# Sums of squares in two short-format products, and delta output sums one tile later

### Which function is being tuned?

```python
a_out = chunked_band_attention(...)                 # 8 heads of 64
a_out = rms_norm(a_out, attn_out_norm_g[l])         # over all 512 columns of a token
o = gated_delta_rule(...)                           # 4 heads of 128
o = rms_norm(o, dn_out_norm_g[l]) * jax.nn.silu(z)  # over the 128 columns of a head
x = x + einsum('bse,ed->bsd', concatenate([a_out, o]), w_out[l])

# gated_delta_rule, per head and chunk:
v_new = u_n - w_n @ S
o     = qd_n @ S + intra_n @ v_new
S     = S * exp(gl_n) + kd_n.T @ v_new
```

### Which lines change?

- The sums of squares become two float32r products each: one of the rounded squares, one of the rest. This holds for `dn_pe_osum` (2 instructions in place of one float32 product) and `att_sum` (4 in place of 2).
- For the delta outputs ScalarE squares the same PSUM bank twice, once into a float32r tile and once into float32, and VectorE subtracts (`dn_dve_lo`). For attention ScalarE copies the summed squares into float32r and VectorE subtracts (`att_sum_lo`).
- `dn_pe_osum(m-1)` leaves the end of step m. `dn_pe_osum(m-2)` stands after `dn_pe_new(m-1)` instead, and waits for `dn_dve_lo(m-2)`. All that follows from the sums (`dn_act_scale`, `dn_dve_of`, `dn_dve_mixed`) is a tile later too.
- ScalarE copies the new values of tile 1 ahead of the Exp of attention's sums. `att_acc(2)` moves ahead of `dn_u_copy` in step 1.
- In the output projection two token tiles rather than three run for every k before the third, and `dn_pe_osum(6)` comes after `dn_pe_new(7)`.

```diff
             def dn_act_square(act, m):
                 act.wait_ge(S["out_mm"], m + 1)
                 ge(act, S["osum"], m)
+                act.activation(OSQP[:, 0, :, :], heads(dn_out_bank(m)), ACT.Square).then_inc(S["osq"], 1)
+                ge(act, S["olo"], m)
                 act.activation(OSQ[:, :, :], heads(dn_out_bank(m)), ACT.Square).then_inc(S["osq"], 1)
...
                 dn_act_new(act, 0)
+                act.wait_ge(A["acc"], 3)
+                act.activation(ASQP[:, 0, :], ASQ[:, 0, :], ACT.Copy).then_inc(A["split"], 1)
                 dn_act_square(act, 0)
                 act.wait_ge(A["sums"], 1)
                 for th in range(2):
                     act.activation(ARS[...], ps[:, 4 + 3 * th, :], ACT.Ln, ...)
-                act.wait_ge(A["ln"], 2)
+                dn_act_new(act, 1)
+                act.wait_ge(A["root"], 2)
                 act.activation(ARS, ARS, ACT.Exp, scale=-0.5)
-                for m in range(1, NT):
-                    if m > 1:
+                for m in range(2, NT):
+                    if m > 2:
                         dn_act_new(act, m - 1)
-                        dn_act_square(act, m - 1)
-                    dn_act_scale(act, m - 1)
+                    dn_act_scale(act, m - 2)
+                    dn_act_square(act, m - 1)
                     if m in (5, 6):
...
                 dn_act_new(act, NT - 1)
+                dn_act_scale(act, NT - 2)
                 dn_act_square(act, NT - 1)
                 dn_act_scale(act, NT - 1)
...
+            def dn_dve_lo(dve, m):
+                dve.wait_ge(S["osq"], 2 * m + 2)
+                dve.tensor_tensor(OSQP[:, 1, :, :], OSQ[:, :, :], OSQP[:, 0, :, :].bitcast(F32), ALU.subtract).then_inc(S["olo"], 1)
...
+            def att_sum_lo(dve):
+                dve.wait_ge(A["split"], 1)
+                dve.tensor_tensor(ASQP[:, 1, :], ASQ[:, 0, :], ASQP[:, 0, :].bitcast(F32), ALU.subtract).then_inc(A["split"], 1)
...
                 for c in range(2):
                     dn_t_add(dve, m, c)
-                if m >= 2:
-                    dn_dve_of(dve, m - 2)
+                if m == 1:
+                    att_acc(dve, 2)
+                else:
+                    dn_dve_lo(dve, m - 2)
+                if m >= 3:
+                    dn_dve_of(dve, m - 3)
                 for c in range(2):
                     dn_u_copy(dve, m, c)
                     dn_masked(dve, m, 1, c)
-                if m >= 2:
-                    dn_dve_mixed(dve, m - 2)
-                else:
-                    att_acc(dve, 2)
+                if m == 1:
+                    att_sum_lo(dve)
+                if m >= 3:
+                    dn_dve_mixed(dve, m - 3)
                 dn_dve_st(dve, m - 1)
...
                 dn_dve_r(dve, NT - 1)
+                dn_dve_lo(dve, NT - 2)
+                dn_dve_of(dve, NT - 3)
+                dn_dve_mixed(dve, NT - 3)
                 dn_dve_of(dve, NT - 2)
                 dn_dve_mixed(dve, NT - 2)
+                dn_dve_lo(dve, NT - 1)
                 dn_dve_of(dve, NT - 1)
...
             def dn_pe_osum(pe, m):
-                pe.wait_ge(S["osq"], m + 1)
+                pe.wait_ge(S["olo"], m + 1)
...
-                pe.matmul(ps[:, osum_bank(m), :], ones_r[:, :].bitcast(F32), flat(OSQ[:, :, :]), start=True, stop=True)
+                for part in range(2):
+                    mm = pe.matmul(ps[:, osum_bank(m), :], ones_r[:, :], flat(OSQP[:, part, :, :]), start=(part == 0), stop=(part == 1))
...
             def att_sum(pe):
-                pe.wait_ge(A["acc"], 3)
+                pe.wait_ge(A["split"], 2)
                 for th in range(2):
-                    mm = pe.matmul(ps[:, 4 + 3 * th, :], ones_r[:, :].bitcast(F32), ASQ[...], start=True, stop=True)
+                    for part in range(2):
+                        mm = pe.matmul(ps[:, 4 + 3 * th, :], ones_r[:, :], ASQP[:, part, ...], start=(part == 0), stop=(part == 1))
...
                 dn_pe_new(pe, m - 1)
+                if m >= 2:
+                    dn_pe_osum(pe, m - 2)
                 for c in range(2):
                     dn_pe_turn(pe, m, c)
                     dn_pe_p(pe, m, 1, c)
...
                 if m == 1:
                     att_sum(pe)
-                dn_pe_osum(pe, m - 1)
...
                 for k in range(4):
-                    for t in range(3):
-                        if k == 0 and t == 2:
+                    for t in range(2):
+                        if k == 0 and t == 1:
                             dn_pe_new(pe, last)
-                            pe.wait_ge(S["oln"], NT - 1)
-                            pe.wait_ge(S["of"], NT - 1)
+                            dn_pe_osum(pe, last - 1)
                         out_pe(pe, k, t)
                     if k == 0:
                         dn_pe_out(pe, last)
                     if k == 1:
                         dn_pe_osum(pe, last)
+                pe.wait_ge(S["oln"], NT - 1)
+                pe.wait_ge(S["of"], NT - 1)
+                for k in range(4):
+                    out_pe(pe, k, 2)
                 pe.wait_ge(S["oln"], NT)
```

More of the change, by code:

```diff
@@ L217, in hymba_block @@
         dn_ring = ["KD", "NL", "UT", "IN", "KN", "TT"]
-        dn_layout = ([("pad_dn", [P, 7 * T + 4 * P], F32)] + [(n, [P, NHD, P], F32) for n in dn_one]
+        dn_layout = ([("pad_dn", [P, 6 * T + 4 * P], F32), ("OSQP", [P, 2, NHD, P], F32R)] + [(n, [P, NHD, P], F32) for n in dn_one]
                      + [(n, [P, 2, NHD, P], F32) for n in dn_ring])
@@ L231, in hymba_block @@
         PT, SX = att
-        PP, VNEW, OSQ, ORS, STATE = dna[1:6]
-        KD, NL, UT, IN, KN, TT = dna[6:]
+        OSQP, PP, VNEW, OSQ, ORS, STATE = dna[1:7]
+        KD, NL, UT, IN, KN, TT = dna[7:]
         WO = outs[0]
@@ L237, in hymba_block @@
         UVD = ffn2[1]
-        (proj_l, late_l, mix_l, sq_l, pre_l, inv_l, uv_l, wx_l, hb1_l, rawu_l, xr_l) = overlapped(
+        (proj_l, late_l, mix_l, sq_l, asq_l, pre_l, inv_l, uv_l, wx_l, hb1_l, rawu_l, xr_l) = overlapped(
             [("PROJ", [P, NPROJ, T], F32)],
@@ L243, in hymba_block @@
             [("pad_sq", [P, V0, T], F32), ("SQS", [P, 2, T], F32R)],
+            [("pad_asq", [P, V0 + 2, T], F32), ("ASQP", [P, 2, T], F32R)],
             [("pad_pre", [P, K0 + 1, T], F32), ("GR", [P, 2, NHD, P], F32), ("BR", [P, 2, NHD, P], F32),
@@ L259, in hymba_block @@
         SQS = sq_l[1]
+        ASQP = asq_l[1]
         GR, BR, DD = pre_l[1:4]
@@ L280, in hymba_block @@
         SQ, RS, GT, VT = (PROJ[:, j, :] for j in (26, 27, 24, 25))
-        ASQ, ARS = PROJ[:, V0:V0 + 2, :], PROJ[:, V0 + 2, :]
+        ASQ, ARS = PROJ[:, V0:V0 + 2, :], PROJ[:, V0 + 1, :]
         ps = ctx.enter_context(nc.psum_tensor("ps", [P, 8, HALF], F32))
@@ L290, in hymba_block @@
         ext_in, ext_filled, ext_out = sem("ext_in"), sem("ext_filled"), sem("ext_out")
-        gain_ffn_in = sem("gain_ffn_in")
         bias_in = [sem(f"bias_in{pair}") for pair in range(NPAIR)]
@@ L428, in hymba_block @@
              ("room", "acc", "gt_turned", "masked", "scores", "biased", "prob", "turned", "pt0", "pt1", "pv", "inv", "scaled", "ao",
-              "sq", "sums", "ln", "rs", "mix")}
+              "sq", "split", "sums", "root", "mix")}
         G = {n: sem("gate_" + n) for n in ("in", "act", "dve", "cum", "back", "zero")}
@@ L436, in hymba_block @@
               "pre_out", "keys_out", "block_out", "solve", "ks_mm", "r",
-              "new_mm", "new", "out_mm", "kv_mm", "st", "osq", "osum", "oln", "ors", "of", "mixed")}
+              "new_mm", "new", "out_mm", "kv_mm", "st", "osq", "olo", "osum", "oln", "ors", "of", "mixed")}
         rows_in = [sem("dn_rows_in0"), sem("dn_rows_in1")]
@@ L1340, in _ @@
                     act.activation(ARS[:, th * HALF:(th + 1) * HALF], ps[:, 4 + 3 * th, :], ACT.Ln, bias=eps_col[:, :],
-                                   scale=1.0 / HALF).then_inc(A["ln"], 1)
-                act.wait_ge(A["ln"], 2)
-                act.activation(ARS, ARS, ACT.Exp, scale=-0.5).then_inc(A["rs"], 1)
-                for m in range(1, NT):
-                    if m > 1:
+                                   scale=1.0 / HALF).then_inc(A["root"], 1)
+                dn_act_new(act, 1)
+                act.wait_ge(A["root"], 2)
+                act.activation(ARS, ARS, ACT.Exp, scale=-0.5).then_inc(A["root"], 1)
+                for m in range(2, NT):
+                    if m > 2:
                         dn_act_new(act, m - 1)
-                        dn_act_square(act, m - 1)
-                    dn_act_scale(act, m - 1)
+                    dn_act_scale(act, m - 2)
+                    dn_act_square(act, m - 1)
                     if m in (5, 6):
@@ L1357, in _ @@
                 act.wait_ge(S["mixed"], NT)
-                act.dma_start(gain_ffn_bc[:, :], gain_ffn.partition_broadcast(P)).then_inc(gain_ffn_in, 16)
+                act.dma_start(gain_ffn_bc[:, :], gain_ffn.partition_broadcast(P)).then_inc(small_in, 16)
```

(24 more changed lines are left out.)

### What did one profiled run look like?

How to read it: one execution, slowest core, us unless ns; L and a number is a source line. 1 busy time by engine, 2 the same in 40 slices (tenths; PEclk the granted TensorE clock), 3 DMA queues, 4 the chain that set the end, 5 groups by cost and what they waited for, 6 DMA issues and landing times.

```text
span 1281.6 us, 18251 instructions
## 1 busy us (share of the span) xinstructions
PE 1265.0 (99%) x6908; PEld 1060.4 (83%) x6908; DVE 751.1 (59%) x1035; ACT 581.4 (45%) x932; POOL 760.1 (59%) x515
## 2 busy tenths in 40 slices
PE   8999999999999999999999999999999999999998
PEld 7888888888878888988887888888888888888887
DVE  5566656846926765743687665665644566435452
ACT  6587655652136765642453332323333324544441
POOL 4354577764426572143158996889778875654541
PEclk9999999999999999999999999999999999999999
DMA  4711354531134014542212454443344427985663
GB/s 184 259 55 35 96 154 139 147 91 50 39 82 160 3 50 144 182 169 99 83 50 89 166 221 189 161 159 127 134 175 189 189 109 268 319 289 182 202 194 147
DMA packets 83951, 185.12 MB, mean 144 GB/s; under 512 B 20937, under 2 KB 33297, under 8 KB 76825
## 3 DMA queue, kind: packets, MB, share of 16 engines
q1 hardware_dynamic: 78144, 180.22, 41.2%
q10 hardware_dynamic: 5720, 3.74, 1.0%
HBM read 129.58 MB, written 56.98 MB: 146 GB/s over the span
## 4 chain that ended last, share of the span: by engine, by line
PE 91%; DVE 3%; ACT 2%; POOL 2%; issue 1%; DMA 0%; ACTq 0%; DVEq 0%; POOLq 0%
PE ps L2254 29%; PE ps L391 24%; PE ps L2279 16%; PE ps L414 7%; PE ps L2071 2%; PE ps L2105 2%; PE ps L2093 1%; PE ps L2051 1%; PE ps L2034 1%; DVE SX L1832 1%; PE ps L376 1%; POOL WR L857 1%; PE ps L2136 1%; PE ps L2164 1%; PE ps L2152 1%
## 5 line engine op out<-in xcount | busy, mean ns | idle before, releaser
L391 PE MATMUL ps<-HT,SPLIT 128*128 128x512 f32 (+1 forms) x1392 | 317.5, 385 | 0.0
L391 PEld LDWEIGHTS ps<-HT,SPLIT 128*128 128x128 f32 x1392 | 252.6, 188 | 49.3
L2279 PE MATMUL ps<-S,HI 128*128 128x512 f32 x616 | 189.6, 389 | 0.0
L1036 POOL TENSOR_TENSOR S<-RAB,S 128x512 fp32r<-128x512 f32 x77 | 107.3, 1398 | 91.7 <-ACT S L1207 91.4
L2279 PEld LDWEIGHTS ps<-S,HI 128*128 128x128 f32 x616 | 115.6, 188 | 23.9
L2254 PE MATMUL ps<-S,WR 128*128 128x512 f32 x516 | 120.5, 389 | 0.0
L2279 PE MATMUL ps<-S,LO 128*128 128x512 f32 x308 | 119.8, 389 | 0.0
L1710 DVE TENSOR_TENSOR LO<-RAB,HI 128x512 fp32r<-128x512 f32 x77 | 64.4, 844 | 92.7 <-ACT HI L1204 92.6
L2254 PE MATMUL ps<-HI,WR 128*128 128x512 f32 x360 | 114.7, 389 | 0.0
L2254 PEld LDWEIGHTS ps<-S,WR 128*128 128x128 f32 x516 | 96.8, 188 | 20.3 <-POOL WR L857 0.2
L2254 PE MATMUL ps<-HI,WX 128*128 128x512 f32 x344 | 112.6, 389 | 0.6 <-ACT UV L1172 0.6
(11 more groups left out here) (285 smaller groups left out, 2563.5 us busy)
## 6 DMA issues: line engine op xcount, KB each, us to landing
hidden<-HB SPq DMA_DIRECT2D x11, 1792.0 KB, 6.6
RAB<-hidden SPq DMA_DIRECT2D x77, 256.0 KB, 3.1
RAW<-units SPq DMA_DIRECT2D x36, 512.0 KB, 3.9
RAWG<-w_gate SPq DMA_DIRECT2D x11, 1024.0 KB, 10.7
RAWU<-w_up SPq DMA_DIRECT2D x11, 1024.0 KB, 4.9
RAWD<-w_down SPq DMA_DIRECT2D x11, 1024.0 KB, 8.8
down_t<-RAWD SPq DMA_DIRECT2D x11, 1024.0 KB, 3.9
RAB<-down_t SPq DMA_DIRECT2D x44, 256.0 KB, 3.6
```

The costliest lines, as they stand in the source:

```text
L391: mm = pe.matmul(ps[:, bank + a // HALF, a % HALF:a % HALF + width], w, right[other][:, k, a:a + width], start=(k == order[0] and part == ...
L1036: pool.tensor_tensor(down_b(q, 1), RAB[:, q % RAWS, 1, :], down_b(q, 0).bitcast(F32), ALU.subtract).then_inc(R["b_lo"], 1)
L2279: mm = pe.matmul(ps[:, bank + t, :], down_a(q, part)[:, t * P:(t + 1) * P], down_b(q, other), start=(p == 0 and i in (1, 6, 5, 7) and part ...
```

### What were the times without the change?

| what | value |
|---|---|
| median of 3 runs | 1284.33 us (1282.11 to 1285.46) |
| span of the profiled execution | 1281.6 us |
| TensorE busy | 1265.0 us, 99% of the span |
| VectorE, ScalarE, GpSimd busy | 751.1, 581.4, 760.1 us |
| delta steps, first P0 to the last state product | 479 to 550 us |
| output projection | 551 to about 620 us |

### Faster or slower?

The edit hardly moved the run time (+0.36%).

The changed kernel takes 1287.47 us in the median of 9 runs, the kernel before 1283.92. The ratio is 1.0036, with a 95% interval of 1.0025 to 1.0047. A second timing, among the experiments, gave 1.0027 (1.0017 to 1.0037). It is slower by about a third of a percent, inside the range, and in the direction of the predicted sum (+2.2), which was too small. The profiled execution has a span of 1283.2 us and a time of 1285.32.

What follows compares the result with a forecast made beforehand. TensorE, busy 99% of the span, was taken to bound the kernel, with P0 waiting for `dn_u_add` each step. Terms -3.2 - 1.4 + 3.9 + 2.1 + 0.75 = +2.2 us gave 1286.5 on the median; range 1281.0 to 1291.5.

Steps and rivals of the forecast that it cites:

- start, P0 of step 2: From step 1 into step 2: P0 waits for `dn_u_add` alone and starts at 489.0 instead of 492.16, -3.2 us.
- other stalls of steps 2 to 7: Delta steps 2 to 7: waits beyond six plain steps, behind ScalarE's copies, all vanish, -1.4 us.
- insertion behind the new values: Between `dn_pe_new` and turn: two short products and a wait for `dn_dve_lo` cost 0.65 us a step, 3.9 for six.
- GpSimd in steps 6 and 7: VectorE's subtraction waits for GpSimd's running lo operation, 0.44 us in step 6 and 1.65 in step 7; +2.1, bounds 0 to 4.4.
- the end: After `dn_pe_new(7)`: the last sums wait for squares, mixed product and subtraction, +0.75 us, bounds 0 and 1.2.
- clock falls in the delta steps: Rival: TensorE's clock falls to 1.2 GHz over the six steps, up to 1340 us; chance 0.03.
- What bounds a step: At P0 of each step: it waits for `dn_u_add` behind the state update, so the 0.96 us sums' product sits in a hole.
- 0.25 of wait: Ahead of the moved sums in each step: TensorE waits 0.25 us for `dn_dve_lo`, bounds 0 and 0.35.
- 0.05 back at P0: At P0 of each step: 0.05 us comes back, as 0.42 exceeds the 0.37 of a released P0.
- ScalarE's schedule: ScalarE after new: VNEW to 1.8 us, Ln to 3.75, Exp to 5.7, squares to 6.9, then hi copies.

Runs made afterwards that it cites:

- The swap of two calls on ScalarE: Changed kernel with ScalarE's squares issued ahead of the inverse root in steps 2 to 7: 1284.05 us, ratio 1.0005 of the kernel before.
- the three versions with the old place: Changed kernel's start with float32 delta sums back at the step's end, a tile later: 0.9971 of the kernel before; attention's sums float32 too: 0.9979; hi copies moved: 0.9971.
- its three nearest versions: Changed kernel with squares ahead of the inverse root, 1284.05 us; with the delta sums' two products issued twice, 1292.18; with eight unread products ahead of P0, 1287.22.
- The version with the old place: Changed kernel with delta sums as one float32 product at the step's end again, a tile later, squares in two buffers: 1279.40 us, 0.9971 of the kernel before.

### Why was the prediction right, and where it was off?

| term of the sum | predicted | measured in the profiles |
|---|---|---|
| start, P0 of step 2 | -3.2 | -3.33 |
| other stalls of steps 2 to 7 | -1.4 | gone: the steps are plain but for the terms below |
| insertion behind the new values | +0.65 a step, 3.9 | 0.62 a step, 3.7 |
| GpSimd in steps 6 and 7 | +2.1 | +3.3 (1.8 and 1.5) |
| the end | +0.75 | +0.87 |
| clock falls in the delta steps | 0 (chance 0.03 of 56) | none in this profile; in other executions, size open |

**What bounds a step** was read rightly. P0 follows `dn_u_add` by 0.43 with or without the sums in front of it, and the pair of runs that adds 0.46 us behind the new values and 0.96 ahead of P0 shows it. The product's short form saves TensorE 0.4 to 0.5 us a step, in a place where TensorE was waiting anyway, and its new place costs 0.61. That the price of a step came out within 0.03 is partly luck. The prediction had 0.46 for the products, 0.25 of wait and 0.05 back at P0. The rows have 0.57 from the sums' start to turn, 0.04 of wait and nothing back: the 0.29 between a weight load that was waited for and its product does not return here, where load and product both start at 501.06.

**The start** came as worked out, with both VectorE operations blocked once and neither late. The order is worth three quarters of it.

**The step that failed** is ScalarE's schedule in "GpSimd in steps 6 and 7". It let the inverse root follow the new values at 1.8 and had the squares done at 6.9. In truth `dn_act_scale` waits for the mixed product of the tile before, since both use one tile (ORS), and that comes only after the level-1 masks. In step 5 Ln starts 5.3 behind the new values instead of 3.06, the squares end 8.9 behind them, and the hi copies put GpSimd's first lo operation 0.4 ahead of the subtraction in both steps. So the subtraction was held for 1.8 us in both steps (2.48 less 0.68), rather than for 0.44 and 1.65. In step 7 0.3 of it came back: `dn_pe_ks(7)` needs only the state, and without the sums' product in front of it starts 1.29 behind `dn_pe_u` (549.45 to 550.74) instead of 1.58 (548.50 to 550.08). The mechanism was the stated one, and the bounds (0 to 4.4) held it; only its size was wrong, and with it most of the 0.9 us by which the whole sum was too small. The lo operations were taken at 2.2 each; the records of one that nothing holds up give 2.35. The swap of two calls on ScalarE takes 3.1 us of it away.

**The clock** was given a chance of 0.03 as an all-or-nothing case, from an idle time of 1.45 us without a fall. That was the wrong way to price it: it is a short fall in some executions, and the trace of the kernel before has one.

```profile
385.37 1.51 PE L2071 MATMUL ps<-PROJ 64*128 64x128 f32 x20 [1.36 <-DVE neg_max L1832]
```

The granted clock is 1.00 up to 386.5 there and 0.50 (1.2 GHz) from 386.5 to 389.5. All nine profiles have this idle time of 1.36 us, some 95 us ahead of the delta steps; four have the fall (the kernel before and the three versions with the old place), five do not (the changed kernel twice and its three nearest versions). So a fall does not follow from the idle time alone. TensorE's products and idle times up to it are the same in both, so nothing here says that the division is more than chance, and what decides between one execution and the next stays open.

The idle times of 1.7 us seem to bring falls on more often. Of 17 executions of the changed kernel 7 had a mean clock below 0.999 (spans of 1285.0 to 1289.3 us, against 1283.2 to 1284.1 at 1.000), of 36 of the kernel before none (14 have 0.999), of 11 with the swap (no idle time over 1.2 us in steps 6 and 7) none, of 22 of the three versions with the old place one. Three of the four profiles with idle times of 1.7 us show the fall directly behind one of them. The mean clock is too coarse to count single falls: the profiled execution of the kernel before, which is not among the 36, has 0.998 with one fall, and that of the changed kernel timed again 0.999 with one. What the falls add to the medians stays open too. In the steps themselves they cost 0.3, 0.4 and 1.6 us net in the three profiles. The profile without a fall accounts for 3.1 us of the difference, the medians for 3.5 to 3.6, the first ratio for 4.6.

**The end** was right in kind: the last sums wait for two squares, a mixed product and a subtraction. But the wait is about half of the 0.87 (0.39 of idle time, some 0.55 against where the next product would have started, 560.42), and the sums of tile 6 are most of the rest. The version with the old place has no such wait and pays 0.89.

### What carries over to other kernels?

A shorter product on the busiest engine gains nothing where that engine waits behind it for something else; look at what the instruction after it needs, and when that is ready. Test it by adding work at both places, and read in the trace how long the added work really took. When a step's result is moved a step later, follow every engine's list to the buffers it shares with the step before: one wait that is not in the diff set where GpSimd and VectorE met. The version that beats both kernels here keeps the old product where it cost nothing and takes only the new order of the start.

### What did the runs show of the hardware?

- In every meeting shown here a VectorE operation with two SBUF inputs waited until the running GpSimd operation ended, and went ahead of the next one. The 128x512 subtraction took 0.68 us free and 2.48 when it started 0.42 behind a GpSimd operation of 2.35; it ended 0.55 behind that operation's end at 532.39, and the next GpSimd operation took 2.82 instead of 2.35.
- The granted clock fell behind idle times of 1.7 us in 3 of 4 profiles (0.66 to 0.73 of full speed over a stretch of 5 us), and behind one and the same idle time of 1.36 us in 4 of 9 (0.66 in 385 to 390). Behind the holes of 0.9 us it did not in any.
- Two float32r products of 512 columns take 0.57 from their start to the next product (501.06 to 501.63), two more of them 0.47 on top (501.34 to 502.38 for four); the float32 product of the same columns takes 0.96 (516.15 to 517.11). Eight float32r products of 128 columns, each with its weight load, take 0.96 as well (506.51 to 507.47).
